# Time-mix products of a four-layer block: keys scaled and squared on ScalarE, one weight split and one reciprocal moved

**Trace summary.** How to read it: one execution, slowest core, us unless ns; L and a number is a source line. 1 busy time by engine, 2 the same in 40 slices (tenths; PEclk the granted TensorE clock), 3 DMA queues, 4 the chain that set the end, 5 groups by cost and what they waited for, 6 DMA issues and landing times.

```text
span 2736.3 us, 52352 instructions
## 1 busy us (share of the span) xinstructions
PE 2571.3 (94%) x22506; PEld 2523.0 (92%) x22506; DVE 1653.5 (60%) x1896; ACT 1183.2 (43%) x1614; POOL 144.8 (5%) x85
## 2 busy tenths in 40 slices
PE   7999999999999887977988999999999999999997
PEld 7999999889999886977977999989999999999997
DVE  6556666565564884483464555548666666666675
ACT  5445455453444631331334333455444444444463
POOL 0000000005200031121000000000000000000000
PEclk9999999899999998797897999999999999999999
DMA  5444434344555430230331555544555555555443
GB/s 222 153 155 145 153 139 149 127 141 173 182 187 190 165 129 14 78 139 2 108 123 68 189 188 188 185 170 170 186 186 184 184 184 184 184 184 184 169 154 123
DMA packets 60053, 420.02 MB, mean 154 GB/s; under 512 B 6512, under 2 KB 8688, under 8 KB 9616
## 3 DMA queue, kind: packets, MB, share of 16 engines
q1 hardware_dynamic: 59712, 417.26, 42.7%
q0 software_dynamic: 208, 0.75, 0.1%
HBM read 415.89 MB, written 2.10 MB: 153 GB/s over the span
## 4 chain that ended last, share of the span: by engine, by line
PE 85%; DVE 8%; ACT 3%; POOL 2%; issue 1%; DMA 0%; DVEq 0%; SPq 0%; POOLq 0%; ACTq 0%
PE banks L220 26%; PE banks L222 25%; PE banks L221 25%; DVE weights_lo_sb L198 2%; PE banks L1158 1%; POOL rw_tile_sb L1310 1%; PE banks L1069 1%; PE banks L1148 1%; PE banks L1157 1%; PE banks L555 1%; PE banks L1544 0%; PE banks L568 0%; PE banks L1195 0%; PE banks L1206 0%; PE banks L1543 0%
## 5 line engine op out<-in xcount | busy, mean ns | idle before, releaser
L220 PE MATMUL banks<-xa_hi_sb,weights_hi_sb 128*128 128x256 f32 (+1 forms) x4864 | 1392.2, 286 | 59.7 <-DVE xa_lo_sb L348 18.9
L222 PE MATMUL banks<-xa_hi_sb,weights_lo_sb 128*128 128x256 f32 (+1 forms) x4864 | 1377.8, 283 | 0.0
L221 PE MATMUL banks<-xa_lo_sb,weights_hi_sb 128*128 128x256 f32 (+1 forms) x4864 | 1375.7, 283 | 0.0
L198 DVE TENSOR_TENSOR weights_lo_sb<-raw_weights_sb,weights_hi_sb 128x1024 fp32r<-128x1024 f32 x786 | 940.3, 1242 | 315.6 <-ACT weights_hi_sb L184 309.3
L184 ACT CAST weights_hi_sb<-raw_weights_sb 128x1024 fp32r<-128x1024 f32 x786 | 779.4, 1047 | 621.9 <-DMA raw_weights_sb<-weights 621.6
L220 PEld LDWEIGHTS banks<-xa_hi_sb,weights_hi_sb 128*128 128x128 f32 x4864 | 923.0, 190 | 66.0 <-issue 39.7
L221 PEld LDWEIGHTS banks<-xa_lo_sb,weights_hi_sb 128*128 128x128 f32 x4864 | 925.6, 190 | 0.5
L222 PEld LDWEIGHTS banks<-xa_hi_sb,weights_lo_sb 128*128 128x128 f32 x4864 | 923.3, 190 | 0.0
L220 PE MATMUL banks<-xb_hi_sb,weights_hi_sb 128*128 128x256 f32 (+1 forms) x688 | 196.5, 286 | 2.7 <-DVE low_flat_sb L1669 1.3
L222 PE MATMUL banks<-xb_hi_sb,weights_lo_sb 128*128 128x256 f32 (+1 forms) x688 | 195.6, 284 | 0.0
L221 PE MATMUL banks<-xb_lo_sb,weights_hi_sb 128*128 128x256 f32 (+1 forms) x688 | 195.5, 284 | 0.0
(11 more groups left out here) (380 smaller groups left out, 2080.1 us busy)
## 6 DMA issues: line engine op xcount, KB each, us to landing
raw_weights_sb<-weights SPq DMA_DIRECT2D x393, 1024.0 KB, 4.8
h_sb<-h SPq DMA_DIRECT2D x4, 544.0 KB, 8.2
out<-h_sb SPq DMA_DIRECT2D x4, 512.0 KB, 2.9
masks_sb<-consts_rw POOLq DMA_DIRECT2D x1, 352.0 KB, 4.9
params_sb<-params SPq DMA_DIRECT2D x1, 305.5 KB, 5.1
consts_first_sb<-consts_first SPq DMA_DIRECT2D x1, 304.0 KB, 12.5
ple_sb<-ple_in POOLq DMA_DIRECT2D x1, 256.0 KB, 3.0
consts_sb<-consts SPq DMA_DIRECT2D x1, 192.0 KB, 12.3
```

The costliest lines, as they stand in the source:

```text
L198: dve.tensor_tensor(c.w_lo[n % RAW][:, half], c.raw[n % RAW][:, half], c.w_hi[n % RAW][:, half].bitcast(F32), ALU.subtract).then_inc(c.sem ...
L220: pe.matmul(out, w_hi[:, k, a], x_hi[:, tile, cols], start=begin, stop=False)
L221: pe.matmul(out, w_hi[:, k, a], x_lo[:, tile, cols], start=False, stop=False)
L222: done = pe.matmul(out, w_lo[:, k, a], x_hi[:, tile, cols], start=False, stop=end)
```

**Timings so far.**

- time, median of 3 (range): 2737.14 us (2735.2 to 2739.61)
- the profiled execution's own time: 2738.05 us
- its span: 2736.3 us
- PE busy: 2571.3 us (94%)
- DVE busy: 1653.5 us (60%)
- ACT busy: 1183.2 us (43%)
- POOL busy: 144.8 us (5%)
- mean granted TensorE clock: 0.955
- chain that ended last: PE 85%, DVE 8%, ACT 3%, POOL 2%

**Task.**

```python
def rwkv7_mixer(z, mu, w0, w2, a0, a2, g2, k_k, k_a, r_k, lnx_w, lnx_b):
    z = z + (token_shift(z) - z) * mu
    r, k, v, wd, ad, gd = jnp.split(z, RW_SPLITS, axis=-1)
    w_log = -jax.nn.softplus(-(w0 + jnp.tanh(wd) @ w2).astype(jnp.float32)) - 0.5
    decay = jnp.exp(-jnp.exp(w_log))
    a = jax.nn.sigmoid(a0 + ad @ a2)
    g = jax.nn.sigmoid(gd) @ g2
    kk = heads(k * k_k).astype(jnp.float32)
    kk = kk / jnp.maximum(jnp.sqrt(jnp.sum(kk * kk, axis=-1, keepdims=True)), 1e-12)
    k = k * (1 + (a - 1) * k_a)
    y = rwkv7_scan(r_h, heads(decay), k_h, v_h, kk, a_h)
    ...
    bonus = (jnp.sum(r_h * k_h * r_k, axis=-1, keepdims=True) * v_h).reshape(B, S, RW_WIDTH)
    return (y + bonus) * g
```

**Modification.** ScalarE takes over the scaling and squaring of k from GpSimd: it computes the square of k times `k_k` directly from k, and then the scaled key. The split of slot n+9 is cast by ScalarE before the exponentials and subtracted by VectorE before the first reciprocal. The splits of n+7 and n+8 come one level earlier in the running sum. The second reciprocal goes behind the shift and mix of r.

```diff
@@ rw_act
         m.then_inc(S("wa_taken"), 1)
+        act.wait_ge(S("rw_taken_out"), 3 * b + 1)
+        if b:
+            act.wait_ge(S("rw_out"), 1)
+        for j in range(4):
+            act.activation(t["bon"][:, j, :], t["k"][:, j, :], ACT.Square, scale=c.param("k_k", 4 * b + j))
+        for j in range(4):
+            m = act.activation(t["kk"][:, j, :], t["k"][:, j, :], ACT.Copy, scale=c.param("k_k", 4 * b + j))
+        m.then_inc(S("kk_squared"), 1)
         split_hi(c, act, n + 7)
         act.wait_ge(S("kk_summed"), b + 1)
         act.activation(t["bon"][:], half(2), ACT.Sqrt).then_inc(S("kk_rooted"), 1)
         split_hi(c, act, n + 8)
+        split_hi(c, act, n + 9)
         act.wait_ge(S("logs_ready"), b + 1)
...
-        split_hi(c, act, n + 9)
         split_hi(c, act, n + 10)
         split_hi(c, act, n + 11)
-        if b:
-            act.wait_ge(S("rw_out"), 1)
         act.wait_ge(S("slot_used"), n + 10)
@@ rw_pool
-        pool.wait_ge(S("rw_taken_out"), 3 * b + 1)
-        for j in range(4):
-            m = pool.tensor_scalar(t["kk"][:, j, :], t["k"][:, j, :], c.param("k_k", 4 * b + j), None, ALU.mult)
-        st.did(m)
-        pool.tensor_tensor(t["bon"][:], t["kk"][:], t["kk"][:], ALU.mult).then_inc(S("kk_squared"), 1)
-
         pool.wait_ge(S("wa_taken"), b + 1)
...
         st.did(m)
+        pool.wait_ge(S("kk_squared"), b + 1)
         pool.tensor_tensor(t["k"][:], t["k"][:], t["r"][:], ALU.mult).then_inc(S("key_scaled"), 1)
@@ rw_dve
-            if level in (1, 4):
-                split_lo(c, dve, n + (7 if level == 1 else 8))
+            if level in (0, 3):
+                split_lo(c, dve, n + (7 if level == 0 else 8))
...
         st.did(dve.tensor_scalar(t["bon"][:], t["bon"][:], 1e-12, None, ALU.max))
+        split_lo(c, dve, n + 9)
         dve.reciprocal(t["bon"][:, 0:2], t["bon"][:, 0:2])
-        split_lo(c, dve, n + 9)
-        st.did(dve.reciprocal(t["bon"][:, 2:4], t["bon"][:, 2:4]))
         split_lo(c, dve, n + 10)
         dve.wait_ge(S("slot_used"), n + 9)
         dve.wait_ge(S("key_scaled"), b + 1)
         shifted(c, dve, st, t, 1, 4, "mu_rkv", 4 * b, t["r"], "rw_taken", n + 11)
+        st.did(dve.reciprocal(t["bon"][:, 2:4], t["bon"][:, 2:4]))
         st.did(dve.tensor_tensor(t["kk"][:], t["kk"][:], t["bon"][:], ALU.mult))
```

**After the run.** About level: a run takes 0.41% less time than it did.

The changed kernel took 2726.32 us (median of 7 runs, 2726.06 to 2728.45), the kernel before 2737.14 us in the 7 runs beside it: a ratio of 0.9959, 95% interval 0.9948 to 0.9971, 10.8 us less. The profiled execution took 2727.89 us with a span of 2726.1 us. Over 31 runs on the chip of the first four experiments the kernel before had a median of 2738.26 us (2733.87 to 2741.62).

The account below looks back on a forecast made before the run. TensorE was taken to be bound by VectorE's list up to the multiply that frees its banks. Terms of 2.6 + 3.3 + 1.2 = 7.1 us a half, 14 us in all, gave 2723 us, range 2715 to 2731 us.

Parts of the forecast that it names:

- The squares on ScalarE and an undisturbed split of n+8 end the log decays 2.6 us sooner.: Norms' chain: starts 1.9 us earlier, split of n+8 2.0 us shorter, one running-sum level 1.3 us more: 2.6 us.
- The reciprocal leaves the list: 3.3 us a half.: VectorE's list: the second reciprocal, 3.3 us, goes behind the multiply that frees the banks TensorE waits for.
- The split of n+9 leaves GpSimd's products and that of n+10 falls under them: 1.2 us.: VectorE's splits: n+9 falls from 5.9 to 2.4 us, n+10 grows from 2.4 to about 4.7 us: 1.2 us gained.
- The 7.4 us wait turns into a longer one for the banks, of some 6 us.: TensorE's wait for n+9's low part vanishes, mostly becoming a wait of some 6 us for the freed banks.
- The split of n+12 comes in time.: The moved reciprocal delays VectorE's split of n+12 just to the moment TensorE wants it; nothing charged.
- Behind the multiply, TensorE works on at its old pace, and later stages only shift.: After the bank-freeing multiply, TensorE runs n+10 to n+13 almost without a wait; later stages only shift; nothing charged.
- the 14.2 us of the sum: Both halves together: three terms, 2.6 + 3.3 + 1.2 = 7.1 us in each half, given as 14 us in all.

Follow-up runs that it names:

- the first four experiments: Four kernels: changed, second reciprocal put back, 2732.46 us; before, with only that reciprocal moved, 2736.82; k's scaling and squaring on ScalarE, 2730.39; n+9's split sooner, 2734.92 us.

**Why the prediction was right in direction and too large by nearly a third.**

Forecast were 14.1 us less, 2723 us; measured were 10.8 us less, 2726.3 us. The main cause of the gain is the one forecast: TensorE cannot begin slot n+10 before VectorE's multiply has freed the four banks of r, and the change shortens VectorE's list (its work in order) ahead of it. That multiply came 8.4 us sooner behind that of k in the first half (35.3 us, not 43.6) and 8.9 us in the second (36.4 us, not 45.3). The two touched stretches, from the multiply of k to that of v in each half, are 15.2 us shorter together. Step by step:

- *The squares on ScalarE and an undisturbed split of n+8 end the log decays 2.6 us sooner.* It was 2.9 us (VectorE's last operation on them starts 23.9 us behind the multiply of k, not 26.8), and by the terms of the prediction: the split of n+8 starts 2.1 us sooner, is 2.0 us shorter, and has a level of 1.2 us more behind it. What the prediction did not see is that GpSimd's product of the key moves up with the squares, beside the split of n+7, which grew from 2.5 to 4.6 us. That cost nothing here, since VectorE had slack at this place before: 1.8 us of waiting for ScalarE's cast of n+8, and 1.6 us in a copy of the running sum that took 1.80 us beside GpSimd's product of the squares and takes 0.23 us now. With the scaling and squaring alone on ScalarE the kernel went from 2738.3 to 2730.4 us, the largest single part.
- *The reciprocal leaves the list: 3.3 us a half.* It does leave it, but put back alone it delayed the multiply by 1.7 us in the first half and 2.2 us in the second, since a reciprocal isn't stretched beside GpSimd's products (3.35 and 3.30 us) and shelters the split behind it (2.36 us, against 4.04 us without it). The prediction had that stretch in its next term, at 2.3 us. With the reciprocal put back the kernel took 2732.5 us.
- *The split of n+9 leaves GpSimd's products and that of n+10 falls under them: 1.2 us.* The two took 5.9 + 2.4 = 8.3 us before and 2.4 + 4.0 = 6.4 us after: 1.9 us. The Trainium skill, "SBUF — State Buffer", section "SBUF: two separate sides", calls the port pair that VectorE and GpSimd share an exclusive lock, held for the whole instruction, against VectorE operations with two SBUF inputs. By that rule the splits stand still and the reciprocals do not; the trace agrees, with 4.0 to 5.9 us against 2.36 us for the splits.
- *The 7.4 us wait turns into a longer one for the banks, of some 6 us.* It became one of 5.2 us.
- *The split of n+12 comes in time.* It did: TensorE's matmuls of n+10 to n+13 stand without a gap in both halves.
- *Behind the multiply, TensorE works on at its old pace, and later stages only shift.* **This step failed**, in two places. First, TensorE's two waits, 7.4 and 2.4 us with the small slot between them, became one right before n+10. From the r multiply to the v multiply it needs 28.0 and 27.3 us after, 27.3 and 26.0 us in the first trace before, 26.0 and 27.5 us in the second. A single half is chance, but the sum of both is not: 53.3 to 53.5 us in the four traces of kernels with the late wait for n+9 and a wait for the multiply behind it, and 55.3 to 55.8 us in the three traces where the split of n+9 comes sooner. So 2.1 us are given back. Before, much of the low clock fell on the small slot n+9 (0.68 and 0.51), with the next wait behind it; now it falls on n+10. Windows after show n+9 at a granted clock of 1.00, 2.4 GHz, and n+10 begun at 0.50, the lower level of 1.2 GHz, and at 1.00 some microseconds on (the last row is the start of n+10 in the second half, where before had 34 matmuls in 4 us at 1.00):

```profile
981.70:984.70 3.00, 2.90 (x25) 1.00 0.52 167
989.80:993.80 4.00, 4.00 (x19) 0.50 0.00 0
993.80:997.80 4.00, 4.00 (x33) 0.93 0.00 0
998.00:1004.80 6.80, 6.80 (x60) 1.00 0.48 166
1179.20:1183.20 4.00, 3.98 (x22) 0.64 0.01 4
```

- Second, outside the touched stretches the changed kernel took 5.0 us more than the first trace of before, where the program is the same. A second trace of the unchanged kernel shows 2.1 us of these 5.0 too (2596.2 us outside the touched stretches, not 2594.1; 2599.1 after), so that part is chance of the one execution. It shows in two bursts: 62 and 12 matmuls took 3.3 and 3.0 us at a clock of 0.92 and 1.00 in the first trace, 5.3 and 5.2 us at 0.50 in the second; in the changed kernel they ran at the lower clock in part (0.67 and 0.57). The rest, 2.9 us in this pair, isn't separated from chance. The medians of whole runs put the loss outside at 15.2 - 10.8 = 4.4 us, or at 3.3 us by the larger set of runs of before, if the touched stretches are as long in the other executions as in the traced ones. Why the changed kernel should lose there stays open.

So the forecast number came nearer than its steps. The multiply moved by 17.3 us in both halves and not by the 14.2 us of the sum, 3.1 us more; against that stand the 2.1 us given back behind it and the 4.4 us that are left over for the rest of the program, both charged with nothing: 14.2 + 3.1 - 2.1 - 4.4 = 10.8 us. That two errors stood against each other is luck.

The Trainium skill, "TensorE: Matmul & The Clock Gate", section "What's actually happening", says that the same kernel shows different counts of matmuls at the lower clock from run to run. The traces agree: two executions of one program had the same 62 matmuls in 3.3 and in 5.3 us.

The parts are not additive either: by the multiply in the first half, the squares alone, the reciprocal alone and the split of n+9 alone bring 3.4, 3.4 and 3.8 us, 10.5 us, and the change as a whole 8.4 us. Moving the reciprocal alone left TensorE held 7.4 us by the low part of slot n+9. By the time it brought 1.4 us (ratio 0.9984 to 1.0004, so perhaps nothing), by its trace 4.9 us in the touched stretches, in an execution that was slower elsewhere.

**What to carry to other kernels.**

Where an engine stops in turn for several things that one other engine makes, sum the other engine's list up to the last of them: an early stop that is taken away mostly comes back at the last one (with the split of n+9 alone made sooner, the wait of 7.4 us went and that for the multiply grew from 2.4 to 6.9 us), and a late item taken away gives little beyond the stop that is left behind the early one. Operations of VectorE with two SBUF inputs belong where GpSimd is still, and so does a copy; reciprocals belong where it works. And of a saving in waits, take off what TensorE loses by starting its next slot after a longer unbroken wait (2.1 us here in two halves), and expect some microseconds of a long program to come or go by the clock in stages that nobody touched.

**What the runs showed of the hardware that was not expected.**

- VectorE's list is reproducible to less than 0.1 us, TensorE's time is not. From the multiply of k to that of r in the first half, two executions of the kernel before both took 43.6 us; from there to the multiply of v, where TensorE works without a gap once it has begun n+10, 27.3 and 26.0 us, with the same matmuls. In the second half it was the other way round, 26.0 and 27.5 us.
- A copy on VectorE is held up beside GpSimd as well: one of 128x128 took 1.80 us beside GpSimd's product of the squares and 0.23 us with GpSimd idle.
- GpSimd is stretched as well. Its four multiply-and-adds that make the key's factor from a took 3.9 us before and 6.1 us after, where they lie beside VectorE's mix of k and the split of n+6:

```profile
958.02 6.05 POOL L1316 TENSOR_SCALAR rw_tile_sb<-rw_tile_sb,params_sb,small_sb 128x256 f32<-128x256 f32 x4 [23.44 <-ACT rw_tile_sb L1244]
```
- The mean granted clock of an execution tells little of its time: the second trace of before had the higher mean (0.957 against 0.955) and the longer span (2738.6 against 2736.3 us). What the mean hides is where the lower clock falls: in the second trace two bursts of matmuls ran at 0.50 that ran at 0.92 and 1.00 in the first, 4.2 us longer together.
